# Hybrid decoder layer on eight cores: zero stores, weight conversions and loads placed anew

### Which function is being tuned?

```python
h = rms_norm(x, attn_norm_g)                              # x: (8, 4096, 1024)
c_q, c_kv, k_pe, rq, rk, rv, rg = split(h @ w_in)         # 2496 columns
a_out = mla_group(c_q, c_kv, k_pe, ...)                   # causal latent attention, 4 heads
r_out = retention_group(rq, rk, rv, rg, ...)              # chunkwise retention, 4 heads
x = x + concatenate([a_out, r_out]) @ w_out
x = x + memory_cross_attention(rms_norm(x), rms_norm(mem), ...)    # 256 memory tokens
hm = rms_norm(x, moe_norm_g)
x = x + hierarchical_moe(hm, ...)   # 32 experts of width 256; each token goes to 2 of them
```

### What was edited?

The 96 conversions are no longer issued at every step of phase B but one per token tile, 32 in each of phase A, phase B and phase 3. The zero stores go from phase B to phase 3. In phase A the loads of `xb`, `xt` and `tab` for tile t+2 are issued at stage 2 of tile t; in phase B the loads of retention rows and residual rows are issued four tiles ahead, into six buffers each instead of two and three. The staging buffers of phase B's weights go from two to four, and TensorE waits for those weights at the first output projection instead of at the start.

```diff
+        d_wb = keep.soft("ew_cast", 2)
+        casts = [0]
+        def cast_experts(k):
+            for n in range(casts[0], min(96, casts[0] + k)):
+                if n >= 2:
+                    pool.wait_ge(*d_wb[n % 2](16 * (n // 2)))
+                pool.dma_start(out=ewb_all[...], in_=ew_d[n % 3][rows(n // 3), :]).then_inc(*d_wb[n % 2].up(16))
+            casts[0] = min(96, casts[0] + k)
...
                 def pa_sp():
+                    def load(t):
+                        if t >= 2:
+                            sp.wait_ge(*ss(t - 1))
+                        sp.dma_start(out=xt[t % 2][:], in_=x_d[rows(t), :]).then_inc(*d_xt[t % 2].up(16))
...
+                        sp.dma_start(out=tab[t % 4][:], in_=tab_d[:, t, :]).then_inc(*d_tab[t % 4].up(16))
+                    load(0)
+                    load(1)
                     for t, st in order:
-                        if st == 0:
...
+                        if st == 2 and t + 2 < NT:
+                            load(t + 2)
...
                 def pa_pool():
+                    for t in range(2):
+                        pool.dma_start(out=xb[t][:], in_=x_d[rows(t), :]).then_inc(*d_xb[t].up(16))
                     for t, st in order:
-                        if st == 0:
-                            if t >= 2:
-                                pool.wait_ge(*B.full(("xT", t - 2)))
-                            pool.dma_start(out=xb[b][:], in_=x_d[rows(t), :]).then_inc(*d_xb[b].up(16))
...
                         elif st == 2:
+                            if t + 2 < NT:
+                                pool.wait_ge(*B.full(("xT", t)))
+                                pool.dma_start(out=xb[b][:], in_=x_d[rows(t + 2), :]).then_inc(*d_xb[b].up(16))
+                            cast_experts(1)
                             if t >= 2:
                                 pool.wait_ge(*B.full(("qkT", t - 2)))
...
-                zt = p2("zt", [128, 2, 1024], BF16)
-                stage = p2("stage2_", [128, 1024], F32, 2)
+                stage = p2("stage2_", [128, 1024], F32, 4)
-                x_t, r_b = p2("x2t", [128, 1024], F32, 3), p2("r_b", [128, 512], BF16, 2)
+                x_t, r_b = p2("x2t", [128, 1024], F32, 6), p2("r_b", [128, 512], BF16, 6)
...
                 def pb_sp():
+                    def load(t):
+                        if t >= 6:
+                            sp.wait_ge(*B.full(("aoT", t - 6)))
+                        sp.dma_start(out=r_b[t % 6][:], in_=rout_d[rows(t), :]).then_inc(*d_rb[t % 6].up(16))
+                        if t >= 6:
+                            sp.wait_ge(*d_x1o[t % 6](16 * (t // 6)))
+                        sp.dma_start(out=x_t[t % 6][:], in_=x_d[rows(t), :]).then_inc(*d_x1[t % 6].up(16))
+                    for t in range(4):
+                        load(t)
                     for ev in order:
                         if ev[0] == "out" and ev[2] == 0:
...
-                            for r in range(t * per, (t + 1) * per, 256):
-                                sp.dma_start(out=xs_d[r:r + 256, :]..., in_=zt[:]).then_inc(*z_st.up(16))
+                            if ev[1] + 4 < NT:
+                                load(ev[1] + 4)
...
                 def pb_pool():
-                    cast = 0
                     for ev in order:
-                        if ev[0] == "out" or (ev[0] == "qk" and ev[3] % 4 == 3):
-                            if cast < 96:
...
+                        if ev[0] == "out" and ev[2] == 3:
+                            pool.wait_ge(*B.full(("o1", ev[1])))
+                            cast_experts(1)
...
                 def pb_pe():
-                    pe.wait_ge(*wo_ld.all())
-                    for s in wo_cast:
-                        pe.wait_ge(*s.all())
                     for ev in order:
+                        if ev == ("out", 0, 2):
+                            pe.wait_ge(*wo_ld.all())
+                            for s in wo_cast:
+                                pe.wait_ge(*s.all())
...
                 def p3_sp():
+                    per = NPOS // NT
                     for t, st in order:
                         if st == 0:
...
                             sp.dma_start(out=x1t[t % 5][:], in_=x1_d[rows(t), :]).then_inc(*d_x1[t % 5].up(16))
+                            if t == 0:
+                                sp.wait_ge(*z_mk(1))
+                            for r in range(t * per, (t + 1) * per, 256):
+                                sp.dma_start(out=xs_d[r:r + 256, :]..., in_=zt[:]).then_inc(*z_st.up(16))
+                    sp.wait_ge(*z_st.all())
...
                 def p3_pool():
+                    pool.memset(zt[:], 0.0).then_inc(*z_mk.up())
...
                             pool.dma_start(out=hm_d[rows(t), :], in_=hm_b[b][:]).then_inc(*d_hm[b].up(16))
+                            cast_experts(1)
```

More of the change, by code:

```diff
@@ L174, in build_program @@
         sigs = Sigs(nc, es)
+        keep = Sigs(nc, es)
         B = Banks(nc, es)
@@ L245, in load_scaled @@
             return cast
+        d_wb = keep.soft("ew_cast", 2)
[4 more added lines that the diff above has]
+                    pool.wait_ge(*d_wb[n % 2](16 * (n // 2)))
+                pool.dma_start(out=ewb_all[rows(n // 3), (n % 3) * 2048:(n % 3 + 1) * 2048], in_=ew_d[n % 3][rows(n // 3), :]).then_inc(*d_wb[n % 2].up(16))
+            casts[0] = min(96, casts[0] + k)
         pkv = es.enter_context(ExitStack())
@@ L375, in pa_sp @@
                 def pa_sp():
-                    for t, st in order:
-                        if st == 0:
-                            if t >= 2:
[L379 to L385, removed]
+                    def load(t):
+                        if t >= 2:
+                            sp.wait_ge(*ss(t - 1))
+                        sp.dma_start(out=xt[t % 2][:], in_=x_d[rows(t), :]).then_inc(*d_xt[t % 2].up(16))
+                        if t >= 4:
+                            sp.wait_ge(*qra(t - 3))
+                            sp.wait_ge(*B.empty(("k", t - 4)))
+                            sp.wait_ge(*B.empty(("a", t - 4)))
+                        sp.dma_start(out=tab[t % 4][:], in_=tab_d[:, t, :]).then_inc(*d_tab[t % 4].up(16))
+                    load(0)
+                    load(1)
+                    for t, st in order:
+                        if st == 2 and t + 2 < NT:
+                            load(t + 2)
                         elif st == 7:
@@ L730, in pa_pool @@
                 def pa_pool():
+                    for t in range(2):
+                        pool.dma_start(out=xb[t][:], in_=x_d[rows(t), :]).then_inc(*d_xb[t].up(16))
                     for t, st in order:
                         b, s1 = t % 2, sm1[t % 4]
-                        if st == 0:
-                            if t >= 2:
-                                pool.wait_ge(*B.full(("xT", t - 2)))
-                            pool.dma_start(out=xb[b][:], in_=x_d[rows(t), :]).then_inc(*d_xb[b].up(16))
-                        elif st == 1:
+                        if st == 1:
                             pool.wait_ge(*row(5 * t + 1))
@@ L803, in phase_b @@
                 QT = p2("QT", [128, 4, 6, 128], BF16, 2)
-                zt = p2("zt", [128, 2, 1024], BF16)
-                z_mk, z_st, d_wb, d_q = sigs.new("zero_tile"), sigs.new("zeros_out"), sigs.soft("ew_cast", 2), sigs.new("q_in", 2)
+                d_q = sigs.new("q_in", 2)
                 w_ld, wo_ld = sigs.new("gain_ret"), sigs.soft("w_out")
                 gn = p2("gn", [128, 4])
-                stage = p2("stage2_", [128, 1024], F32, 2)
+                stage = p2("stage2_", [128, 1024], F32, 4)
                 sp.dma_start(out=gn[:], in_=gn_d[:, :]).then_inc(*w_ld.up(16))
@@ L815, in phase_b @@
                     pool.dma_start(out=w_out[:, c, :], in_=w_out_d[:, c, :]).then_inc(*wo_ld.up(16))
-                pool.memset(zt[:], 0.0).then_inc(*z_mk.up())
                 wo_cast = load_scaled([(w_out[:, c, :], w_out_d[:, c, :], gn[:, c - 4:c - 3], 1024) for c in range(4, 8)], stage, "p2")
@@ L830, in phase_b @@
                 aoT = p2("aoT", [128, 8, 128], BF16, 2)
-                d_x1, d_rb, d_x1o, pvd, rcs = sigs.new("x_res", 3), sigs.new("ret_in", 2), sigs.new("x1_out", 3), sigs.new("pv"), sigs.new("recip")
+                d_x1, d_rb, d_x1o, pvd, rcs = sigs.new("x_res", 6), sigs.new("ret_in", 6), sigs.new("x1_out", 6), sigs.new("pv"), sigs.new("recip")
                 def outs(tiles):
@@ L892, in pb_sp @@
                 def pb_sp():
-                    per = NPOS // NT
+                    def load(t):
[7 more added lines that the diff above has]
+                        load(t)
                     for ev in order:
                         if ev[0] == "out" and ev[2] == 0:
[L896 to L904, removed]
-                            for r in range(t * per, (t + 1) * per, 256):
```

(30 more changed lines are left out.)

### Where does the old version spend its time?

How to read it: one execution, slowest core, us unless ns; L and a number is a source line. 1 busy time by engine, 2 the same in 40 slices (tenths; PEclk the granted TensorE clock), 3 DMA queues, 4 the chain that set the end, 5 groups by cost and what they waited for, 6 DMA issues and landing times.

```text
span 3240.2 us, 49000 instructions; the slowest of 8 cores (3202.9 to 3240.2 us)
## 1 busy us (share of the span) xinstructions
PE 1933.8 (60%) x14020; PEld 1203.7 (37%) x14020; DVE 1224.7 (38%) x3149; ACT 1185.7 (37%) x2461; POOL 776.2 (24%) x892
## 2 busy tenths in 40 slices
PE   0477777754577889950687888850057767676000
PEld 0243433422344455520355555530045555455000
DVE  4366666652111111111456556653012223223333
ACT  0355656542245567721344444420022223223000
POOL 3265565650000000010122222213411010010222
PEclk9999999976889999975799999875578888898555
DMA  4433323229999999976122221113599999998898
GB/s 148 133 74 69 79 66 76 72 56 165 194 194 186 186 171 186 172 166 189 40 82 82 82 82 72 60 40 129 175 313 309 318 319 319 323 303 294 261 283 280
DMA packets 165441, 546.81 MB, mean 169 GB/s; under 512 B 19264, under 2 KB 44480, under 8 KB 155968
## 3 DMA queue, kind: packets, MB, share of 16 engines
q0 software_dynamic: 46272, 221.27, 31.3%
q1 hardware_dynamic: 86656, 204.94, 21.8%
q10 hardware_dynamic: 32256, 117.45, 9.4%
HBM read 412.52 MB, written 243.27 MB: 202 GB/s over the span
## 4 chain that ended last, share of the span: by engine, by line
DMA 36%; PE 25%; DVE 16%; issue 10%; ACT 6%; POOL 4%; ACTq 1%; DVEq 1%; SPq 1%; POOLq 0%; PEldq 0%
DMA ys_s<-s_yt 13%; DMA s_r_b<-rout_s 7%; PE bank L959 3%; DMA s_xo<-out 3%; DMA out<-s_xo 3%; PE bank L1769 3%; PE bank L945 3%; PE bank L946 3%; PE bank L1357 3%; PE bank L984 2%; PE bank L420 2%; PE bank L1316 2%; DMA xs_s<-s_hsb,s_pos 2%; DMA s_hsb<-hm_s 1%; DVE s_qc_b L1403 1%
## 5 line engine op out<-in xcount | busy, mean ns | idle before, releaser
L996 ACT ACTIVATE s_PTt<-bank,s_rsk 128x512 bf16<-128x512 f32 (+1 forms) x576 | 355.1, 651 | 283.1 <-PE bank L946 128.2
L420 PE MATMUL bank<-s_w_all,s_xT 128*128 128x512 bf16 (+1 forms) x1280 | 314.5, 404 | 22.9 <-ACT s_xT L508 16.0
L1769 PE MATMUL bank<-s_XsT,s_wall 128*128 128x256 bf16 x2048 | 273.7, 297 | 82.1 <-DVE s_XsT L1820 75.8
L1769 PEld LDWEIGHTS bank<-s_XsT,s_wall 128*128 128x128 bf16 x2048 | 216.5, 106 | 145.4 <-issue 92.5
L945 PE MATMUL bank<-s_QT,s_KTn 128*128 128x512 bf16 (+1 forms) x576 | 217.4, 377 | 43.8 <-DVE s_KTr L825 43.7
L959 PE MATMUL bank<-s_Vaug,s_PTt 128*128 128x129 bf16 x2112 | 226.9, 226 | 25.3 <-ACT s_PTt L996 25.1
L959 PEld LDWEIGHTS bank<-s_Vaug,s_PTt 128*128 128x128 bf16 x2112 | 167.9, 100 | 153.6 <-issue 53.7
L1834 DVE COPY s_yt<-bank 128x512 f32<-128x512 f32 x128 | 88.4, 691 | 301.6 <-DMA ys_s<-s_yt 281.5
L420 PEld LDWEIGHTS bank<-s_w_all,s_xT 128*128 128x128 bf16 x1280 | 129.4, 104 | 192.3 <-issue 82.6
L1726 POOL DMA_INDIRECT s_wall<-ewb_all,s_widx x64 | 63.9, 998 | 545.4 <-PE bank L1778 530.8
L1778 PE MATMUL bank<-s_wall,s_actT 128*128 128x512 bf16 x512 | 137.2, 402 | 93.7 <-DVE s_actT L1827 83.4
(11 more groups left out here) (321 smaller groups left out, 4018.1 us busy)
## 6 DMA issues: line engine op xcount, KB each, us to landing
ys_s<-s_yt ACTq DMA_DIRECT2D x128, 512.0 KB, 16.8
xs_s<-s_zt SPq DMA_DIRECT2D x64, 512.0 KB, 30.5
s_xrow<-xs_s SPq DMA_DIRECT2D x128, 256.0 KB, 18.2
s_xt<-x SPq DMA_DIRECT2D x32, 512.0 KB, 4.7
ewb_all<-ew_g POOLq DMA_DIRECT2D x32, 512.0 KB, 14.0
ewb_all<-ew_u POOLq DMA_DIRECT2D x32, 512.0 KB, 14.3
ewb_all<-ew_d POOLq DMA_DIRECT2D x32, 512.0 KB, 14.7
s_x2t<-x SPq DMA_DIRECT2D x32, 512.0 KB, 31.7
```

The source lines that it names most:

```text
L420: mm = pe.matmul(B[key][:, 0:n], lhsT=xT[b][:, c, :], rhs=w_all[:, c, a:a + n], start=(c == 0), stop=(c == 7))
L996: act.activation(out=PTt[m % 4][:, 0:n], in_=B[key][:, 0:n], func=AF.Exp, scale=rsk[:, j, h:h + 1]).then_inc(*B.empties(key))
L1769: mm = pe.matmul(B[key][:, k * TS:(k + 1) * TS], lhsT=wgu[k][:, c, fc * 128:(fc + 1) * 128], rhs=XsT[b][:, c, :], start=(c == 0), stop=(c ...
```

### How fast was the old version?

| what | value |
|---|---|
| time, median of 3 runs | 3218.79 us |
| profiled execution, slowest core (core 6) | span 3240.2 us; cores 3202.9 to 3240.2 us |
| granted clock, cores 0 to 3 and 4 to 7 | 0.826 and 0.828 |
| busy: PE, DVE, ACT, POOL | 1933.8, 1224.7, 1185.7, 776.2 us |
| DMA, whole span | 546.81 MB, mean 169 GB/s |
| zero stores, issue to landing | x64, 512.0 KB each, 30.5 us |
| conversions, issue to landing | x32 for each of three kinds, 512.0 KB each, 14.0 to 14.7 us |
| residual loads of phase B (`s_x2t<-x`) | x32, 512.0 KB each, 31.7 us |

### What happened to the run time?

The kernel now needs 2.8% less time.

The changed kernel takes 3137.6 us in the median of 5 runs (3118.75 to 3221.06) against 3218.79 us; two of the five ran with one die at a lower clock, and the ratio of the other three to the runs of the kernel before is 0.9718, 95% interval [0.9691, 0.9744], which is 3128 us, 91 us less.

What follows compares the result with a forecast made beforehand. The prediction took saturated transfers (DMA share 1.00) to bound the latent attention, with TensorE waiting on them. Its terms summed as 3219 - 105 + 18 + 5 = 3137 us, range 3100 to 3175.

Steps and rivals of the forecast that it cites:

- TensorE's waits in the latent attention: Latent attention: waits of 103.6 us for retention rows, 38.0 us for residual rows, 43.7 us at the start should nearly vanish.
- forecast -105 us: Latent attention: gains of 82, some 20 and perhaps 8 us, together 110 us, of which 105 were counted.
- 82 + 20 = 102: Latent attention: 82 us less between 757 and 1390 us; some 20 us less in the last 62 us.
- the prediction had 8: Start of the latent attention: perhaps 8 us less, as all four staged loads then share the transfers.
- the 504 us of TensorE work: Latent attention, 757 to 1390 us: at 91% density this work needs some 551 us instead of 633, 82 us less.
- The sum of 110 us: Latent attention: total of the gains in its main part, last 62 us and start; 105 us of it counted.
- forecast +18 us: Input projection: load and conversion ahead of GpSimd's query addition add 1.1 us per tile, 36 us over 32 tiles; half taken.
- its 0.18 us: Input projection: GpSimd's addition for the queries starts 0.18 us after VectorE releases it, so it has no slack.
- The forecast's half: Input projection: of 36 us if all the added issue time passes on, half was taken, 18 us.
- forecast +5 us: Cross attention: GpSimd has slack; zero stores and conversions cost 5 us for drains and fuller queues.
- Transfers at two thirds of their time: Cross attention: zero stores and conversions bring transfers from a fifth of their time to perhaps two thirds.

### Why was the prediction right in its total, and where its terms were off?

The main cause of the gain: the latent attention was limited by its transfers, and the change took most of them out of it. Two thirds of 96 weight conversions and all 64 zero stores left, the DMA share fell from 1.00 to between 0.35 and 0.49, and the phase shrank from 732 to 581 us in the median core. The forecast of 3137 us lies 9 us from the 3128 us that the ratio of 0.9718 gives; that it meets the median of 3137.6 us to the microsecond is chance. It said that the latent attention (phase B) would shrink by 105 us, and that the input projection (phase A) and the cross attention (phase 3) would pay 18 and 5 us. The total was right; two of the terms were not, and the total is as near as it is because these two errors have opposite signs, which is luck.

- **What of the change counts.** The prediction put the end of TensorE's waits in the latent attention down to the moved transfers and to loads four tiles ahead together. The runs part them. With the loads back at their old depth the phase took 581.9 us against 580.5, with one wait of 1.6 us for retention rows. With all conversions and zero stores back and the loads still four tiles ahead the kernel took 3226.0 us, ratio 0.9994 to the kernel before: TensorE's part ended after 589 us instead of 692, and the phase then stood 98 us until the last conversions had landed. In both forms some 125 MB passed at 183 or 184 GB/s, in about 680 us; that sum was the floor of the phase. A share of 1.00 alone does not say so. With the conversions alone back the share was 0.98 and TensorE was not held up: the phase took 614.0 us, 104 less than with the zero stores back too, and only a tail of 36 us after TensorE's last work was owed to the transfers. With the zero stores alone back it took 579.3 us. So, with the loads four tiles ahead, moving two thirds of the conversions alone brings the phase all the way down, and moving the 34 MB of zero stores alone brings 104 of the 137 us between 718.0 and 581; below that stands TensorE's own part of 545 us.
- **The latent attention, forecast -105 us, measured -151 us.** The idle part was well sized. Between 757 and 1452 us TensorE was busy 538.56 us, so idle 156 us; after, from 766 to 1315 us, it was busy 503.68 us, so idle 45 us: 111 us less, where the prediction had 82 + 20 = 102 for this stretch. The start, ahead of it, gained 10.5 us where the prediction had 8, and the end lost 5 (9.6 us after TensorE's last work, before 4.4). The step that failed is that "the 504 us of TensorE work" between 757 and 1390 us "need some 551 us": it kept the work at its old duration and its density at the old best, 91%. The density came out at 93% and 95%, and the work itself shrank. (The sum of 110 us was also rounded down to 105 without a reason.) One matmul took 538.56 / 4163 = 129.4 ns before and 503.68 / 4122 = 122.2 ns after, as the granted clock rose from 0.83 and 0.95 to 0.99 and 1.00 in the first two stretches; 7.2 ns times 4163 are 30 us. (The trace after lacks the records of 41 matmuls, which make another 5 us of the difference.) The two levels of the clock are 1.2 and 2.4 GHz, and before the change TensorE had stood up to 13.7 us at a time for a retention row. The Trainium skill, "TensorE: Matmul & The Clock Gate", section "What's actually happening", says that "the default state is throttled, and activity releases the throttle"; this case's rows agree: less waiting, a higher granted clock, and shorter matmuls, so a removed wait is paid back a second time. Part of the 151 us may belong to the profiled execution before, which was 21 us longer than the timed median; were all of that in this phase, 130 us would be left, still above 105.
- **The input projection, forecast +18 us, measured +16 us.** The mechanism held: the addition on GpSimd that finishes the queries has no room for work ahead of it. The prediction read its 0.18 us as a delay behind VectorE's release; it is the time that GpSimd stood idle before the addition, so its slack, and the conclusion is the same. 0.62 us for the load and 0.55 us for the conversion were put ahead of it. With both issued behind the additions instead, phase B began at 722.7 us, against 736.1 us for the changed kernel on the same chip and 720.6 us before. So 13.4 us, or 0.42 us a tile, come from the order: 36% of the 1.17 us that were put ahead. The forecast's half was a choice that nothing in its rows fixed, and it came out near. With the conversions gone from this phase but the load still ahead it began at 731 us, so the load's new place costs some 10 us and the conversion, with its traffic, 6. That the extra traffic alone (share 0.27 to 0.42) costs about 2 us, the rest between 720.6 and 722.7, is an estimate from profiles that were not taken side by side.
- **The cross attention, forecast +5 us, too small by far for the slowest core.** Its loop grew from 583.5 to 595.2 us in the median core and to 607.0 in the slowest. On the slowest core ScalarE's wait for tiles of `x1` went from 7.9 us (the first tile alone) to 31.3 us, and these 23.4 us are the growth of the loop there; by core it is 13.0 to 31.3 us. A tile landed in 4.1 us (median) before and in 13.0 us after, on the slowest core. These loads share SyncE's queue with two zero stores per tile, but that is not enough to delay them: with the zero stores there and the conversions moved out, a tile landed in 5.1 us, ScalarE waited for the first two tiles alone, and the loop took 586.2 us in the median core and 589.6 in the slowest. With the conversions there and the zero stores moved out it took 583.5 and 585.8 us. It is the sum of both that does it. The metric is the slowest core, and in the profiled executions its distance to the median core went from 18 to 32 us. With the zero stores alone back in the latent attention the kernel took 3102.74 us, against 3128.26 us for the run beside it that had them in the cross attention. That is 25 us, not 5 (the two runs differ in the latent attention's depth too, which was worth nothing there); it consumed half of the extra gain of the latent attention. "Transfers at two thirds of their time" was a mean, and 0.53 to 0.55 came out of it over the loop, but in bursts. The DMA share from 1500 to 1700 us in the kernel after, in 40 slices of 5 us:

```profile
DMA  0207999999999810000002089999999995000000
```

The queues are full for some 50 us and empty for some 35, and a tile's load that falls into a burst waits with it. In the slowest core the zero stores themselves took 15.9 us to land, and 7.2 us with the conversions out of the way.

- **What the prediction left out.** Between the loop and the experts (phases 5 and 6) the changed kernel takes 193.7 us, before 189.0. Every run with conversions in the cross attention takes 193.7 to 195.8 us there, both runs without them 189.0 and 189.4, with or without zero stores: another 5 us that the conversions cost. Which step between waits for them was not looked at.
- **What stays open.** Phases 5 and 6, with the same code, were 13 us shorter in the median core of the profiled execution after, and 27 us shorter from slowest core to slowest core. In the other runs they took 856.0 to 864.6 us in the median core. No run was made to explain this or the long profiled execution before. Nor was the start of the latent attention taken apart, or the earlier loads of the input projection tried without their new place ahead of the additions.

### What carries over to other kernels?

When the DMA share stands at 1.00 over a phase, ask whether the transfers or an engine sets its length; the share alone does not say. With the conversions alone left in the latent attention the share was 0.98, and TensorE ran on undisturbed. Where the transfers' sum is the longer one, as it was here, prefetching deeper only moves the wait to the phase's end, while moving background transfers to a phase with room shortens it, down to the engine's own work. Do not move everything to the same place: 64 stores cost the loop of the cross attention 3 us, 32 conversions nothing, and both together 12 us in the median core and 23 in the slowest. Judge such a place by the waits of the slowest core and not by the mean share. On an engine without slack, issue transfers behind the operation others wait for: of 1.17 us ahead of it, 0.42 us were paid in each tile.

### What did the runs show of the hardware?

- Two conversions in flight fill all 16 DMA engines by the profile's share: with nothing beside them the share was 1.03, one of 1 MB read and 0.5 MB written finishing every 4.9 us. 96 of them are thus, as an estimate, some 470 us of transfers, 96 times 4.9. The issue of one held GpSimd for 0.52 to 0.55 us. The Trainium skill, "DMA: Bandwidth & Descriptors", section "SWDGE vs HWDGE vs iDMA", says that a cast during a DMA is for GpSimd's queue only; so the 0.55 us has to be placed on that engine. All runs here issued the conversions there, and none tried another queue.
- The rate of a saturated phase depends on the mix. Phase B with everything in it moved 183 or 184 GB/s at a share of 1.00; with the conversions there and the zero stores gone it was 151 to 178 GB/s at 0.98; in phase 5 of the kernel after most slices stand between 313 and 326 GB/s at a share of 0.9 or more. Bytes per second read in one phase are no price for another's transfers.
- A zero store of 512 KB landed in 33.2 us in the saturated phase B with the loads ahead (30.5 before), in 15.9 us in the cross attention beside the conversions, in 7.2 us there without them, and in 8.0 us in phase B without two thirds of the conversions.
